# Thirty-two tokens instead of sixteen summed from gathered rows, and three of sixteen low halves moved from GpSimd to VectorE

## What was changed

The dense product becomes 352 tokens wide. The extra tokens go from 16 to 32, with four partitions each instead of eight, so 32 gathers of extra rows instead of 16 (160 in all, before 144), and 32 instead of 16 gathers of their activations. In the sub-blocks after the first, the low parts of halves 0, 1 and 2 are made by VectorE, right behind its addition of halves 13, 14 and 15 of the sub-block before. The table of gathers is spread anew: rows start at half 9 and come every 1.42 halves (before: from 13, every 1.5), activations of the 128 tokens come every 1.42 to 1.5 halves (before: every 1.33). The residual is loaded in eight pieces instead of four.

```diff
@@ constants and the table of gathers
-EXTRA = 16
+EXTRA = 32
 TV = TD - EXTRA
 E_GROUPS = P // EXTRA
 E_SLOTS = P // E_GROUPS
+E_BLOCK = E_SLOTS // 2
+TURNS = EXTRA * KT // P
+TURN_K = KT // TURNS
+DVE_LOWS = 3
...
     for j in range(E_SLOTS):
-        at.setdefault((2 * j) // 3, []).append(("extra_act", j))
+        at.setdefault(j // 2 if j < E_BLOCK else j - E_BLOCK // 2, []).append(("extra_act", j))
     for e in range(P):
-        at.setdefault(12 + (4 * e) // 3, []).append(("act", e))
+        at.setdefault(25 + (3 * e) // 2 if e < HID_BLOCK else 49 + (71 * (e - HID_BLOCK)) // 50, []).append(("act", e))
     for n in range(E_SLOTS + P):
-        at.setdefault(13 + (3 * n) // 2, []).append(("row", n))
+        at.setdefault(9 + (71 * n) // 50, []).append(("row", n))
     return at
@@ SyncE: loads of the weight halves
-                with sp.Fori(3, w.shape[0] // 4) as i:
-                    for s in range(4):
-                        sp.wait_ge(w_lo_made, 4 * i + (first + s - 3))
-                        sp.dma_start(raw[s][:], w[4 * i + s]).then_inc(w_loaded[s], 16)
+                with sp.Fori(1, w.shape[0] // KT) as s:
+                    for x in range(KT):
+                        if 4 <= x < 4 + DVE_LOWS:
+                            sp.wait_ge(value_low, DVE_LOWS * s + (x - 3 - DVE_LOWS))
+                        else:
+                            sp.wait_ge(w_lo_made, (KT - DVE_LOWS) * s + (first + x - (0 if x < 4 else 3)))
+                        sp.dma_start(raw[x % 4][:], w[KT * s + x]).then_inc(w_loaded[x % 4], 16)
@@ GpSimd
             for q in range(2 * NK):
                 m = 2 * C_V + 4 + q
-                if m < HALVES:
+                if m < HALVES and (q + 4 < KT or (q + 4) % KT >= DVE_LOWS):
                     pool.wait_ge(w_hi_made, m + 1)
@@ VectorE: add_row
-                if n == 0:
-                    dve.wait_ge(extra_act_in, 16 * E_SLOTS)
-                    V.tensor_tensor(extra_hidden, extra_act, extra_gate, ALU.mult).then_inc(extra_hid, 1)
-                    dve.wait_ge(extra_hid, 1)
+                if e < 0 and n % E_BLOCK == 0:
+                    block = slice(n, n + E_BLOCK)
+                    dve.wait_ge(extra_act_in[n // E_BLOCK], 16 * E_BLOCK)
+                    V.tensor_tensor(extra_hidden[:, block], extra_act[:, block], extra_gate[:, block], ALU.mult)\
+                        .then_inc(extra_hid, 1)
+                    dve.wait_ge(extra_hid, n // E_BLOCK + 1)
@@ VectorE: value stage
+            def value_low_half(n):
+                m = 2 * C_V + n
+                dve.wait_ge(w_hi_made, m + 1)
+                V.tensor_tensor(wlo[m % 4][:], raw[m % 4][:], whi[m % 4][:], ALU.subtract).then_inc(value_low, 1)
...
                     V.tensor_tensor(yv[:, x, 0:TV], yv[:, x, 0:TV], value_bank(x)[:, 0:TV], ALU.add).then_inc(y_added, 1)
+                    if s < 15 and x >= KT - DVE_LOWS:
+                        value_low_half(q + 3)
                     for e in rows_added_at(q):
                         add_row(e)
@@ TensorE
+            def low_of(s, x):
+
+                if isinstance(s, int) and s == 0:
+                    return w_lo_made, 2 * C_V + x + 1
+                if x < DVE_LOWS:
+                    return value_low, DVE_LOWS * s + (x + 1 - DVE_LOWS)
+                return w_lo_made, (KT - DVE_LOWS) * s + (2 * C_V + x + 1)
```

More of the change, by code:

```diff
@@ L343, in encoder_block_kernel @@
         gelu_out = [sem(f"gelu_out{b}") for b in range(2)]
-        residual_in = [sem(f"residual_in{k}") for k in range(TT)]
+        residual_in = [sem(f"residual_in{k}") for k in range(KT // 2)]
         gates_read = [sem(f"gate_matrix_in{b}") for b in range(2)]
@@ L358, in encoder_block_kernel @@
         extra_in = sem("extra_tokens_in")
-        extra_act_in = sem("extra_act_in")
+        extra_act_in = [sem(f"extra_act_in{b}") for b in range(2)]
+        value_low = sem("value_low_by_dve")
         extra_hid = sem("extra_hid")
@@ L565, in encoder_block_kernel @@
         gate_index = tab[:, 4 * TD + 5 * P:4 * TD + (5 + TG) * P].bitcast(U32).rearrange("p (a b) -> p a b", a=TG)
-        per_extra = tab[:, 4 * TD + (5 + TG) * P:4 * TD + (5 + TG) * P + 6 * EXTRA]\
-            .rearrange("p (k j) -> p k j", j=EXTRA)
+        per_extra = tab[:, 4 * TD + (5 + TG) * P:4 * TD + (5 + TG) * P + 4 * E_SLOTS]\
+            .rearrange("p (k j) -> p k j", j=E_SLOTS)
         extra_index, extra_act_index = (per_extra[:, k].bitcast(U32) for k in range(2))
-        extra_gate, extra_act, extra_hidden, group_ones = (per_extra[:, k] for k in range(2, 6))
+        extra_gate, extra_act = (per_extra[:, k] for k in range(2, 4))
+        extra_hidden, group_ones = (lmask[:].rearrange("p a b -> p (a b)").bitcast(F32)[:, 2 * P + E_SLOTS * k:2 * P + E_SLOTS * (k + 1)]
+                                    for k in range(2))
         extra_numbers = lmask[:].rearrange("p a b -> p (a b)")[:, 0:2 * P].bitcast(U32).rearrange("p (a b) -> p a b", a=2)
         extra_sums = [early_a[:].rearrange("p a b -> p (a b)"), eg.rearrange("p a b -> p (a b)")]
-        extra_turns = [bank[VALUE_BANK[2 + h]][:, TD:T].rearrange("p (k t) -> p k t", t=EXTRA) for h in range(2)]
+        extra_turns = [bank[VALUE_BANK[2 + h]][:, TD:T].rearrange("p (k t) -> p k t", t=EXTRA) for h in range(TURNS)]
         gate_place = sw.rearrange("p a b c -> p (a b c)")[:, 0:TG * P].rearrange("p (a b) -> p a b", a=TG)
@@ L679, in residual @@
                 def residual(part):
-                    four = slice(TT * part, TT * part + TT)
-                    sp.dma_start(yv[:, four], res_dram[four].rearrange("k p t -> p k t")).then_inc(residual_in[part], 16)
+                    two = slice(2 * part, 2 * part + 2)
+                    sp.dma_start(yv[:, two], res_dram[two].rearrange("k p t -> p k t")).then_inc(residual_in[part], 16)
                 sp.wait_ge(pair_sum, 4 * PAIRS + 3)
@@ L696, in stream_values @@
                 sp.wait_ge(pair_done, 7 * PAIRS - 2)
-                for n in range(4, 12):
+                for n in range(4, KT):
                     sp.wait_ge(w_lo_made, first + n - 3)
                     sp.dma_start(raw[n % 4][:], w[n]).then_inc(w_loaded[n % 4], 16)
-                    if n in (5, 6, 8, 9):
-                        residual((5, 6, 8, 9).index(n))
-                with sp.Fori(3, w.shape[0] // 4) as i:
-                    for s in range(4):
-                        sp.wait_ge(w_lo_made, 4 * i + (first + s - 3))
-                        sp.dma_start(raw[s][:], w[4 * i + s]).then_inc(w_loaded[s], 16)
+                    for part in {4: (0,), 5: (1,), 6: (2, 3), 7: (4,), 8: (5,), 9: (6,), 10: (7,)}.get(n, ()):
+                        residual(part)
+                with sp.Fori(1, w.shape[0] // KT) as s:
[5 more added lines that the diff above has]
+                        sp.dma_start(raw[x % 4][:], w[KT * s + x]).then_inc(w_loaded[x % 4], 16)
             m = p = 0
@@ L776, in gather_extra_act @@
                                              bass.IndirectOffsetOnAxis(extra_act_index[:, j:j + 1], 0))\
-                    .then_inc(extra_act_in, 16)
+                    .then_inc(extra_act_in[j // E_BLOCK], 16)
             def gather_act(e):
@@ L2092, in _ @@
                     q = KT * s + x
-                    if s == 0 and x % TT == 0:
-                        dve.wait_ge(residual_in[x // TT], 16)
+                    if s == 0 and x % 2 == 0:
+                        dve.wait_ge(residual_in[x // 2], 16)
                     if s < 15 and x - 1 in PREPARED_AT:
@@ L2109, in _ @@
                         dve.wait_ge(sparse_saved, 5)
-                    if s == 14 and x in (2, 3):
+                    if s == 14 and 2 <= x < 2 + TURNS:
                         dve.wait_ge(extra_turned, x - 1)
-                        extra = yv[:, HT * (x - 2):HT * (x - 2) + HT, TV:TD]
+                        extra = yv[:, TURN_K * (x - 2):TURN_K * (x - 1), TV:TD]
                         V.tensor_tensor(extra, extra, extra_turns[x - 2], ALU.add)
                     V.tensor_tensor(yv[:, x, 0:TV], yv[:, x, 0:TV], value_bank(x)[:, 0:TV], ALU.add).then_inc(y_added, 1)
+                    if s < 15 and x >= KT - DVE_LOWS:
+                        value_low_half(q + 3)
                     for e in rows_added_at(q):
@@ L2127, in pe_loop, with half @@
                 return nc.Fori(first, end, engines=bass.OrderedEngineSet([mybir.EngineType.PE]), hint_back_edge=True)
-            def half(m, s, out, tiles, k0, first, last, his=xhi, los=xlo, ready=None, width=T):
-                pe.wait_ge(w_lo_made, m + 1)
+            def half(m, s, out, tiles, k0, first, last, his=xhi, los=xlo, ready=None, width=T, low=None):
+                if low is None:
+                    pe.wait_ge(w_lo_made, m + 1)
+                else:
+                    pe.wait_ge(*low)
                 for k in tiles:
@@ L2520, in sub_block_products @@
                         ins.then_inc(sparse_turned, 1)
```

(11 more changed lines are left out.)

## The program it belongs to

```python
def block(args):                                  # tokens, their expert numbers, their gates
    xs, idx, g = args
    u_sel = expert_u[idx]
    a = jnp.einsum('tkd,td->tk', u_sel, xs)
    hid = jax.nn.gelu(a, approximate=False) * g
    return jnp.einsum('tk,tkd->td', hid, expert_v[idx])
```

## The kernel as it stood

| what | value |
|---|---|
| time, median of 3 runs | 4286.95 us (4286.92 to 4291.64) |
| profiled execution | 4291.5 us, span 4289.7 us |
| busy share of the span, PE / DVE / ACT / POOL | 98% / 61% / 37% / 60% |
| value stage, from about 3235 us | PE 98 to 100 us of every 100 from 3300 to 4260 us |
| DMA from 3300 to 4230 us | 306.47 MB, mean 330 GB/s |

### Profiler output for the unedited kernel

One profiled execution on the slowest core, in us unless ns is written; L12 is line 12 of the kernel. 1 busy time (PEld: TensorE's weight loads), 2 busy tenths in 40 slices (PEclk: granted clock), 3 DMA queues, 4 the chain that ended last, 5 costly groups with the idle time before them and its releaser, 6 DMA issues.

```text
span 4289.7 us, 67613 instructions
## 1 busy us (share of the span) xinstructions
PE 4209.2 (98%) x24972; PEld 3838.7 (89%) x24972; DVE 2605.1 (61%) x3690; ACT 1567.2 (37%) x2079; POOL 2557.6 (60%) x1312
## 2 busy tenths in 40 slices
PE   7999999999999999999999999999999999999998
PEld 6888888888887877888899999999999999999998
DVE  5422443345535433897477777777765777777874
ACT  5222333334334432322344444444443333332332
POOL 5333344434443444444588888888008999999874
PEclk9999999999999999999999999999999999999999
DMA  7696566666667874233355555555457999999983
GB/s 248 202 386 184 150 209 190 191 185 189 188 189 232 265 229 137 88 93 122 120 123 125 137 132 124 136 132 129 132 182 266 342 342 340 337 343 334 380 307 113
DMA packets 577095, 885.24 MB, mean 206 GB/s; under 512 B 86512, under 2 KB 424880, under 8 KB 557872
## 3 DMA queue, kind: packets, MB, share of 16 engines
q1 hardware_dynamic: 404704, 597.17, 43.6%
q0 software_dynamic: 80768, 151.36, 12.8%
q10 hardware_dynamic: 91472, 134.72, 8.8%
HBM read 799.27 MB, written 218.06 MB: 237 GB/s over the span
## 4 chain that ended last, share of the span: by engine, by line
PE 45%; issue 17%; POOL 16%; DVE 10%; DMA 7%; ACT 3%; ACTq 2%; DVEq 0%; SPq 0%; POOLq 0%
PE banks L2138 14%; PE banks L2140 14%; PE banks L2139 14%; POOL w_lo L801 8%; DMA w_raw<-w_u 5%; POOL w_lo L730 4%; DVE w_lo L1973 3%; POOL constants L782 2%; POOL arena L794 2%; DVE arena L1996 2%; ACTq L1312 2%; DVE early_mix_or_one_hots L1958 1%; DVE early_mix_or_gates L1967 1%; ACT w_hi L1212 1%; DMA arena<-expert_rows_scratch,constants 1%
## 5 line engine op out<-in xcount | busy, mean ns | idle before, releaser
L2138 PE MATMUL banks<-x_hi,w_hi 128*128 128x512 f32 (+1 forms) x4800 | 1769.3, 369 | 37.2 <-POOL w_lo L801 9.2
L2139 PE MATMUL banks<-x_lo,w_hi 128*128 128x512 f32 (+2 forms) x4928 | 1785.3, 362 | 0.0
L2140 PE MATMUL banks<-x_hi,w_lo 128*128 128x512 f32 (+1 forms) x4800 | 1748.5, 364 | 0.0
L730 POOL TENSOR_TENSOR w_lo<-w_raw,w_hi 128x1024 fp32r<-128x1024 f32 x364 | 900.4, 2476 | 1415.3 <-ACT w_hi L815 1219.1
L2138 PEld LDWEIGHTS banks<-x_hi,w_hi 128*128 128x128 f32 x4800 | 903.3, 188 | 165.4 <-POOL w_lo L801 23.8
L2139 PEld LDWEIGHTS banks<-x_lo,w_hi 128*128 128x128 f32 x4928 | 930.0, 189 | 104.7 <-issue 1.2
L815 ACT ACTIVATE w_hi<-w_raw 128x1024 fp32r<-128x1024 f32 x612 | 643.9, 1058 | 997.7 <-PE banks L2140 796.0
L2140 PEld LDWEIGHTS banks<-x_hi,w_lo 128*128 128x128 f32 x4800 | 902.9, 188 | 108.7
L753 POOL DMA_INDIRECT gate_matrix_scratch<-arena,constants x384 | 741.4, 1931 | 116.9 <-issue 116.9
L801 POOL TENSOR_TENSOR w_lo<-w_raw,w_hi 128x1024 fp32r<-128x1024 f32 x252 | 608.2, 2418 | 88.7 <-ACT w_hi L815 85.4
L2476 PE MATMUL banks<-x_hi,w_lo 128*128 128x256 f32 x1664 | 470.8, 283 | 0.0
(11 more groups left out here) (306 smaller groups left out, 4532.6 us busy)
## 6 DMA issues: line engine op xcount, KB each, us to landing
expert_rows_scratch<-w_v SPq DMA_DIRECT2D x256, 512.0 KB, 5.0
w_raw<-w_u SPq DMA_DIRECT2D x256, 512.0 KB
w_raw<-w_v SPq DMA_DIRECT2D x256, 512.0 KB
w_raw<-w_in SPq DMA_DIRECT2D x200, 512.0 KB
gelu_scratch<-arena ACTq DMA_DIRECT2D x126, 256.0 KB, 2.5
gate_matrix_scratch<-early_mix_or_one_hots SPq DMA_DIRECT2D x16, 1536.0 KB, 9.5
constants<-gelu_scratch ACTq DMA_DIRECT2D x128, 184.0 KB
early_mix_or_one_hots<-gate_matrix_scratch ACTq DMA_DIRECT2D x30, 736.0 KB, 10.7
```

The lines of the kernel that those rows point to most:

```text
L730: nc.gpsimd.tensor_tensor(wlo[s][:], raw[s][:], whi[s][:], ALU.subtract).then_inc(w_lo_made, 1)
L2138: M.matmul(out, whi[s][:, k], h, start=f, stop=False)
L2139: M.matmul(out, whi[s][:, k], l, start=False, stop=False)
L2140: ins = M.matmul(out, wlo[s][:, k], h, start=False, stop=e)
```

## Forecast, written ahead of the run

TensorE was taken to bound the value stage, DMA close behind: 41 us of shorter matmuls and 9 us of waits would give 4237 us, but DMA limits the gain to about 21 us, hence 4266 us, range 4238 to 4300.

## Measured

Change in run time: -0.77%.

The changed kernel takes 4254.93 us (median of 4 runs, 4251.65 to 4257.56) against 4287.34 us of the kernel before (4 runs): a ratio of 0.9923, 95% interval 0.9907 to 0.9939, or 32 us less. The profiled execution has a span of 4255.7 us, and the granted clock is 0.994 in both.

What follows compares the result with a forecast made beforehand.

Steps and rivals of the forecast that it cites:

- The sum for the matmuls: Value stage, TensorE: 16 columns less at 0.41 ns each over 6,144 matmuls save about 41 us.
- the waits on GpSimd: Value stage: moving 45 low parts off GpSimd, less 32 more gathers, frees some 9 us of TensorE's waits.
- pace of before: Value stage, kernel before: a half took 4.00 / 0.985 = 4.06 us, from TensorE's busy share.
- The limit by DMA: Value stage halves with gathers: 1.44 MB at 366 GB/s, 3.94 us a half, leaving a gain of about 21 us.
- The doubt about DMA staying at 344 GB/s: Strongest way to a slower kernel: late rows hold VectorE and TensorE, 4.19 us a half, about 4311 us.

## Afterwards

### Why the prediction was right on the direction and short on the size

Forecast were 4266 us and a range of 4238 to 4300; measured were 4254.93. The direction and the range held, and the gain was 32 us where 21 were expected. (A half is one 128 x 1024 block of weights, 24 matmuls in the value stage, which is the last quarter of the kernel; its low part is the second piece of its float32 split, made by a subtraction.)

- **Main cause.** The gain comes from taking three of sixteen low parts off GpSimd, which lets TensorE run with fewer waits and makes the narrower matmuls worth something. With the low parts moved alone, at 368 columns, the kernel took 4264.91 us (ratio 0.9941, 25 us); with the width alone, its added gathers included, it took 4293.97 us (1.0009, nothing gained); both together give 0.9923. Without the move the 41 us of the width are lost whole to waits. With both, the time in the value stage that matmuls do not fill is 52 us, against 44 before: 41 us of shorter matmuls less 8 us of added waits are the 33 us by which the stage shrank. What the width adds on top of the move is small, some 9 us by the value stages of the traces (1043.3 and 1034.7 us), and not clear of noise by the ratios, whose intervals overlap (0.9924 to 0.9958 and 0.9907 to 0.9939).
- **The sum for the matmuls was right:** 16 columns at 0.41 ns over 6,144 matmuls, about 41 us. The spacing went from 0.1667 to 0.160 us, which makes 41 us.
- **The step that failed: the waits on GpSimd were put at 9 us.** They were read from TensorE's busy time, 98.5 of 100 us. They were 25 us: with the low parts moved, 700 us held 4,202 matmuls instead of 4,051. A matmul counts as busy for 0.33 us but the next starts 0.167 us after it, so up to 0.167 us of each gap looks busy, here about half of the loss in sum. The profile of the kernel before held the right figure, 583 matmuls in 100 us against 602 in a full window. Missing records, which had been allowed for, do not explain it: the trace has all 6,144 matmuls of the stage, and the 52 or 53 that each line seemed to lack ran before 3240 us, where the rows that were read begin. The busy time of the weight loads showed the loss too: 672.7 of 700 us. The Trainium skill ("Perfetto Trace Analysis", Identifying the Most-Contended Engine) warns that busy time is a bad measure for matmuls because they are pipelined, and this case agrees: a loss of 1.8% by busy time was 3.6% by count.
- **From it followed a wrong pace of before.** A half was taken to need 4.06 us in the kernel before. By count it needed 24 x 700 / 4,051 = 4.15 us from 3300 to 4000 us. By itself that makes the gain larger than forecast.
- **The limit by DMA was right, with its size.** 3.94 us a half was estimated, from 1.44 MB at 366 GB/s. From 3400 to 4100 us the changed kernel moved 368 GB/s and needed 24 x 700 / 4,250 = 3.95 us. That DMA holds it there was shown by moving only half of every gathered row with all instructions kept: 4,344 matmuls in the same 700 us, close to the 4,375 of a full stretch, and 16 us off the kernel by the ratios.
- **The doubt about DMA staying at 344 GB/s did not come true:** that figure was demand, slowed by GpSimd, and not a ceiling. With the low parts moved alone DMA moved 354 GB/s with TensorE full.
- **Not foreseen: the start of the stage.** In the changed kernel 332 matmuls run from 3240 to 3300 us and 594 from 3300 to 3400 us, where full windows would hold about 375 and 625: some 12 us. Moving only half of each gathered row did not cure it (334 and 588). In the timeline GpSimd works there almost without a gap: 2.40 us for a low part and two gathers of 1.2 us with their issue, 4.8 us a half against 3.84 of matmuls. The new table puts two gathers on most of these halves, while nearly all low parts are still GpSimd's. With 16 of the 32 extra gathers of rows and of activations left out, the window from 3300 to 3400 us was full (627 matmuls), and up to 3266 us, where two activation gathers a half remained, the waits stayed. That run relieves DMA too; moving the first gathers alone was not tried.
- **Luck in the size.** The two misses pull opposite ways: the waits of the kernel before were 16 us more than put down, and the start cost some 12 us that were put at nothing. That the time came within 11 us of the forecast is in part luck.
- **VectorE** took the low parts and 16 more rows without setting the end: busy 565 of 700 us in the changed kernel, and 603 with half of each row moved, while TensorE was full.

### What to carry to other kernels

Read a pipelined matmul stage by the count of matmuls in a window against the count of a full one, not by busy time, which hid 13 of 25 us here. Before narrowing the bottleneck's work, sum what each other engine has per step and compare it with the new, shorter step: GpSimd, which set a pace of 4.15 us a half before, left no room for 3.84. A rate reached while something else sets the pace is demand, and the ceiling must come from a stretch that is really bound by it.

### What the runs showed that was not expected

- A DMA share (the busy share of the 16 DMA engines) near 1 does not by itself mean that DMA sets the pace: with the low parts moved alone the share was 0.96 over 700 us and TensorE never waited; in the changed kernel, at 0.98 and with 4% more bytes a second (368 GB/s), it lost 20 of 700 us (4,250 matmuls for 4,375 at 0.160 us).
- The changed kernel's 368 GB/s over 700 us lies above the share of about 358 GB/s of HBM bandwidth for a core and below the 435 GB/s of the 16 DMA engines that the Trainium skill ("DMA: Bandwidth & Descriptors", Specifications) states. The measurement goes past the first figure, and the second was not reached in any of the 100 us windows read (384 GB/s at a share of 1.00 in the changed kernel, 393 with 16 of its extra gathers left out).
- A VectorE subtraction of one half lasted 1.22 us in the median but up to 4.05 us, 1.44 us on average, beside a working GpSimd. The Trainium skill ("GPSIMD Engine Reference", Specifications) says that GpSimd shares its SBUF interfaces with VectorE and that VectorE instructions with two SBUF inputs contend for them; the spread agrees, though no run here isolated it.
